# Positional DFT matmuls issued inside the attention score loop, with the position tables read in two passes

**Profiler page.** One profiled execution on the slowest core, in us unless ns is written; L12 is line 12 of the kernel. 1 busy time (PEld: TensorE's weight loads), 2 busy tenths in 40 slices (PEclk: granted clock), 3 DMA queues, 4 the chain that ended last, 5 costly groups with the idle time before them and its releaser, 6 DMA issues.

```text
span 5774.1 us, 58970 instructions; the slowest of 8 cores (5754.8 to 5774.1 us)
## 1 busy us (share of the span) xinstructions
PE 4199.0 (73%) x18022; PEld 1664.6 (29%) x18022; DVE 1992.5 (35%) x2777; ACT 1547.6 (27%) x2510; POOL 1135.7 (20%) x822
## 2 busy tenths in 40 slices
PE   0056009887979788887965667888989797887976
PEld 0033003333323232333322332323333232323332
DVE  0044003433343433333343443334333434334334
ACT  0033003232232323232221333132323323132322
POOL 0000001312221221312112001213122213213122
PEclk9987558988879797888887777879798887979888
DMA  9942982423233242424233422424242332424242
GB/s 110 133 167 88 121 116 86 160 80 145 92 118 125 84 157 86 155 75 154 78 127 129 171 88 96 155 84 155 74 159 77 132 122 88 157 85 147 75 159 87
DMA packets 150083, 678.09 MB, mean 117 GB/s; under 512 B 16209, under 2 KB 57426, under 8 KB 106450
## 3 DMA queue, kind: packets, MB, share of 16 engines
q1 hardware_dynamic: 144786, 617.96, 30.4%
q0 software_dynamic: 4992, 56.36, 8.5%
HBM read 672.96 MB, written 113.51 MB: 136 GB/s over the span
## 4 chain that ended last, share of the span: by engine, by line
PE 60%; another core or an unknown queue 9%; DVE 9%; DMA 7%; POOL 6%; ACT 5%; issue 4%; SPq 1%; DVEq 0%; ACTq 0%; POOLq 0%
PE bank L149 60%; POOL sb_r L149 3%; DVE sb_tmp L149 2%; DMA sb_wsl<-s_wmain 2%; DVE sb_st L149 2%; DMA sb_xb<-xs 2%; DVE sb_r L149 2%; POOL sb_pt L149 1%; DMA sb_xb<-s_x 1%; POOL sb_cbuf L149 1%; ACT sb_qrqt L149 1%; DVE sb_cbuf L149 1%; ACT sb_htt L149 1%; DVE sb_fxr L149 1%
## 5 line engine op out<-in xcount | busy, mean ns | idle before, releaser
L149 PE MATMUL bank<-sb_ht,sb_wsl 128*128 128x512 bf16 (+2 forms) x8640 | 1847.8, 365 | 443.6 <-DMA sb_ropet<-rope 268.1
L149 PEld LDWEIGHTS bank<-sb_ht,sb_wsl 128*128 128x128 bf16 x8640 | 778.0, 100 | 1412.0 <-issue 579.6
L149 ACT ACTIVATE sb_pt<-bank 128x512 bf16<-128x512 f32 x920 | 525.7, 599 | 448.1 <-PE bank L149 446.0
L149 ACT ACTIVATE sb_sg<-bank 128x512 bf16<-128x512 f32 x504 | 300.6, 596 | 866.2 <-PE bank L149 854.0
L149 PE MATMUL bank<-sb_tsl,sb_fxr 128*128 128x512 bf16 (+1 forms) x2112 | 475.9, 388 | 50.6 <-DVE sb_tmp L149 50.6
L149 POOL TENSOR_TENSOR sb_pt<-sb_pt,sb_masks 128x512 bf16<-128x512 bf16 x248 | 281.1, 1150 | 1114.3 <-ACT sb_pt L149 1114.0
L149 POOL TENSOR_TENSOR sb_acc<-sb_acc,sb_tmp 128x512 f32<-128x512 f32 x144 | 182.1, 1264 | 1477.9 <-DVE sb_tmp L149 1477.9
L149 DVE TENSOR_TENSOR sb_tmp<-bank,sb_sg 128x512 f32<-128x512 f32 x360 | 248.7, 691 | 566.2 <-PE bank L149 524.5
L149 ACT ACTIVATE sb_qrqt<-bank 128x512 bf16<-128x512 f32 x144 | 85.6, 595 | 1146.9 <-PE bank L149 1048.4
L149 ACT ACT_TABLE_LOAD x110 | 141.1, 1283 | 806.8 <-DVE sb_st L149 365.0
L149 DVE TENSOR_TENSOR sb_tmp<-bank,sb_esink 64x512 f32<-64x512 f32 x144 | 99.1, 688 | 720.9 <-PE bank L149 713.5
(11 more groups left out here) (101 smaller groups left out, 3557.6 us busy)
## 6 DMA issues: line engine op xcount, KB each, us to landing
sb_wsl<-s_wmain SPq DMA_DIRECT2D x306, 1152.0 KB, 6.1
sb_tsl<-dfts SPq DMA_DIRECT2D x128, 512.0 KB, 3.9
s_wmain<-wmain POOLq DMA_DIRECT2D x34, 1152.0 KB, 172.6
sb_xb<-s_x SPq DMA_DIRECT2D x72, 512.0 KB, 5.0
sb_xb<-xs SPq DMA_DIRECT2D x64, 512.0 KB, 5.0
s_ht<-sb_htt SPq DMA_DIRECT2D x18, 1024.0 KB, 4.6
sb_ropet<-rope SPq DMA_DIRECT2D x32, 512.0 KB, 6.0
sb_ht<-s_ht SPq DMA_DIRECT2D x12, 1028.0 KB, 5.9
```

The source lines that it names most:

```text
L149: ins = getattr(h, o["fn"][0])(*o["fn"][1], **o["fn"][2])
```

**Old kernel.**

| | value |
|---|---|
| time, median of 3 runs | 5778.6 us (5777.55 to 5780.0) |
| the profiled execution's own time | 5775.53 us |
| its span, slowest core | 5774.1 us (all cores 5754.8 to 5774.1) |
| mean granted TensorE clock of the cores | 0.822 to 0.824 of full speed |
| PE busy | 4199.0 us (73%) |
| DVE / ACT / POOL busy | 1992.5 (35%) / 1547.6 (27%) / 1135.7 us (20%) |
| chain that ended last | PE 60%, DVE 9%, another core or unknown queue 9%, DMA 7%, POOL 6%, ACT 5% |
| position DFT matmuls (with one other form) | x2112, 475.9 us busy |
| position table loads | x128, 512 KB each, 3.9 us to landing |

**Computes.**

```python
# per 128-query block i: 3 local key blocks and 512 context keys in one softmax with a sink
s_loc = jnp.einsum('bqkgd,bjkd->bkgqj', qb, kb).astype(jnp.float32) * scale
s_loc = jnp.where(valid, s_loc, NEG)
s_ctx = jnp.einsum('bqkgd,bckd->bkgqc', qb, k_ctx).astype(jnp.float32) * scale
p = _softmax_with_sink(jnp.concatenate([s_loc, s_ctx], axis=-1), sink_l).astype(v.dtype)
y = einsum(p[..., :3*BLOCK], vb) + einsum(p[..., 3*BLOCK:], v_ctx)

def _fourier(f):
    g = f.reshape(b, s, FOU_GROUPS, FOU_GW).astype(jnp.float32)
    y = jnp.fft.fft2(g, axes=(1, 3), norm='ortho').real

y_a = attn_fn(q, k, v) * silu(z_a); y_b = _short_conv(cb, cc, cx, conv_w_l) * silu(z_b)
y_c = _fourier(fx) * silu(z_c)
merged = gates[0]*(y_a @ w_branch[0]) + gates[1]*(y_b @ w_branch[1]) + gates[2]*(y_c @ w_branch[2])
out = merged @ w_o_l
r = _layernorm(DEEPNORM_ALPHA * x + gate * out) * ln_g_l + ln_b_l
```

**Change tried.** The separate position DFT of a latent tile is gone. Its matmuls are queued as fillers: query blocks 0 and 1 carry the P half and blocks 2 and 3 the Q half, two of the four channel groups each, into banks 6 and 7. Two fillers follow every score matmul and one follows every value matmul, until the queue of the block (34 or 32 matmuls) is empty. Scores now use two banks (4 and 5) instead of four, and the value matmul is one task behind its score instead of three. At the end of each block ScalarE copies bank 6 and VectorE bank 7 to SBUF; these copies are recorded ahead of the normalisation of the block before. Q goes to the accumulator buffers, reread as bf16. As a table is now used for two channel groups at a time, each one is loaded twice per tile. The context tile keeps the old code.

```diff
-                tunits = [(ti_, u_, tb_) for ti_ in range(NT) for u_ in range(NU2) for tb_ in range(2)] + [("p", 0, 0)]
+                tunits = [(ti_, u_, tb_) for ti_ in range(NT) for tb_ in range(2) for rep_ in range(2) for u_ in range(NU2)] + [("p", 0, 0)]
...
-                            cnt["sb"] = (cnt["sb"] + 1) % 4
+                            cnt["sb"] = (cnt["sb"] + 1) % (2 if isS else 4)
...
-                        LA = 3
+                        LA = 1 if isS else 3
+                        fl = []
+                        if isS:
+                            ftb = qb // 2
+                            fgp = [(qb % 2) * 2, (qb % 2) * 2 + 1]
+                            fstate = {}
+                            for u in range(NU2):
+                                for gi, gch in enumerate(fgp):
+                                    for sc_ in range(4):
+                                        def ffn(u=u, gi=gi, gch=gch, sc_=sc_, ftb=ftb, fstate=fstate):
+                                            if u not in fstate:
+                                                fstate[u] = take_tunit()
+                                            tt, B_tt = fstate[u]
+                                            blk = u * 4 + sc_
+                                            if ftb == 1:
+                                                blk = NBS - 1 - blk
+                                            last = (u == NU2 - 1 and sc_ == 3)
+                                            P.op("pe", lambda e: e.matmul(
+                                                banks[6 + gi][:], lhsT=fxr[:, blk, gch * 128:(gch + 1) * 128], rhs=tt[:, sc_, :],
+                                                start=(u == 0 and sc_ == 0), stop=(last and ftb == 1)), [B_fxr, B_tt], [bbuf[6 + gi]])
+                                        fl.append(ffn)
...
                         pend = []
                         for (g, n) in tasks:
                             pend.append((g, n) + emit_s(g, n))
+                            for _ in range(2):
+                                if fl:
+                                    fl.pop(0)()
                             if len(pend) > LA:
                                 emit_pv(*pend.pop(0))
+                                if fl:
+                                    fl.pop(0)()
                         while pend:
                             emit_pv(*pend.pop(0))
+                            if fl:
+                                fl.pop(0)()
+                        while fl:
+                            fl.pop(0)()
+                        if isS:
+                            for gi, gch in enumerate(fgp):
+                                if ftb == 0:
+                                    dst, B_dst = pq[:, gch, :], B_qr
+                                else:
+                                    dst, B_dst = accv[gch // 2][:, (gch % 2) * 512:(gch % 2 + 1) * 512], B_acc[gch // 2]
+                                if gi == 0:
+                                    P.op("act", act_copy(dst, banks[6 + gi][:]), [bbuf[6 + gi]], [B_dst])
+                                else:
+                                    P.op("dve", lambda e, dst=dst, gi=gi: e.tensor_copy(out=dst, in_=banks[6 + gi][:]), [bbuf[6 + gi]], [B_dst])
                         def emit_norm(obs=obs, qs=qs):
...
-                    pbs = [next_bank() for _ in range(8)]
-                    if isS:
-                        for u in range(NU2):
-                            for tb in range(2):
-                                tt, B_tt = take_tunit()
-                                for gch in range(4):
-                                    bk, bb = pbs[tb * 4 + gch]
-                                    for sc_ in range(4):
...
```

More of the change, by code:

```diff
@@ L398, in dump @@
             dbg[name] = o
-            P.dma("sp", o, ap, [B], [B_out], B)
+            Bl = B if isinstance(B, list) else [B]
+            P.dma("sp", o, ap, Bl, [B_out], Bl[0])
         def act_copy(out, in_):
@@ L719, in build_program @@
                 B_acc = [Buf(f"acc{i}") for i in range(2)]
+                accv = [a_[:].bitcast(BF16) for a_ in acc]
                 cnt = {"tmp": 0, "pt": 0, "sg": 0, "acc": 0, "sb": 0}
@@ L957, in build_program, with ffs @@
                         tasks = [(g, n) for n in range(len(chunks)) for g in range(2)]
-                        LA = 3
+                        LA = 1 if isS else 3
[21 more added lines that the diff above has]
+                                for gi, gch in enumerate(fgp):
+                                    def ffs(gi=gi, gch=gch):
+                                        P.op("pe", lambda e: e.matmul(
+                                            banks[6 + gi][:], lhsT=sprow[0:1, gch * 128:(gch + 1) * 128], rhs=altrow[0:1, :],
+                                            start=False, stop=True), [B_sprow, B_const], [bbuf[6 + gi]])
+                                    fl.append(ffs)
                         pend = []
@@ L988, in build_program @@
                         pend_norm.pop(0)()
-                    pbs = [next_bank() for _ in range(8)]
-                    if isS:
-                        for u in range(NU2):
-                            for tb in range(2):
-                                tt, B_tt = take_tunit()
-                                for gch in range(4):
-                                    bk, bb = pbs[tb * 4 + gch]
-                                    for sc_ in range(4):
[L998 to L1010, removed]
+                    if not isS:
+                        pbs = [next_bank() for _ in range(8)]
                         tt, B_tt = take_tunit()
@@ L1021, in build_program @@
                                             rhs=dftp[:, tb, sc_, :], start=(sc_ == 0), stop=(sc_ == 1)), [B_fxr, B_tt], [bb])
[L1022 to L1026, removed]
+                        for gch in range(4):
+                            bkp, bbp = pbs[gch]
+                            bkq, bbq = pbs[4 + gch]
+                            P.op("act", act_copy(pq[:, gch, :], bkp[:]), [bbp], [B_qr])
+                            P.op("dve", lambda e, gch=gch, bkq=bkq: e.tensor_copy(out=pq[:, 4 + gch, :], in_=bkq[:]), [bbq], [B_qt])
                     for gch in range(4):
                         bk, bb = next_bank()
+                        if isS:
+                            qsrc, B_qsrc = accv[gch // 2][:, (gch % 2) * 512:(gch % 2 + 1) * 512], B_acc[gch // 2]
+                        else:
+                            qsrc, B_qsrc = pq[:, 4 + gch, :], B_qt
                         P.op("pe", lambda e, bk=bk, gch=gch: e.matmul(bk[:], lhsT=cdft[:, 0, :], rhs=pq[:, gch, :], start=True, stop=False),
                              [B_const, B_qr], [bb])
-                        P.op("pe", lambda e, bk=bk, gch=gch: e.matmul(bk[:], lhsT=cdft[:, 1, :], rhs=pq[:, 4 + gch, :], start=False, stop=True),
-                             [B_const, B_qt], [bb])
+                        P.op("pe", lambda e, bk=bk, qsrc=qsrc: e.matmul(bk[:], lhsT=cdft[:, 1, :], rhs=qsrc, start=False, stop=True),
+                             [B_const, B_qsrc], [bb])
                         P.op("dve", lambda e, bk=bk, gch=gch: e.tensor_tensor(out=yc[:, gch, :], in0=bk[:], in1=zc[:, gch, :], op=ALU.mult),
@@ L1072, in build_program @@
                     if l == 0 and tix == 0:
-                        dump("mg", mg[:], [128, 8, T], BF16, B_qt)
+                        dump("mg", mg[:], [128, 8, T], BF16, [B_qt, B_qr])
                     if tix + 1 < len(tiles):
```

**Estimate beforehand.** TensorE was taken to bound attention and position DFT in the sixteen latent tiles. 92 us at full clock plus 10 us for clock falls gave 102 against 100, 35 us over sixteen tiles: 5810 us, range 5640 to 6000.

**Outcome.** The edit cost 2.4% of the run time.

The changed kernel is slower: 1.0236 times the time of the kernel before (95% interval 1.0195 to 1.0277), median 5916.0 us against 5783.6 us on the same chip. In some executions the cores of one die ran at a lower clock: the medians hold them, the ratios, which are used from here on, leave them out, and the tile times of the experiment with both moves are taken from a core of the other die. The profiled execution took 5911.1 us.

A forecast was written before the change was run, and what follows sets the result against it.

The forecast's parts named there:

- Fillers lift the clock to full speed: Attention in latent tiles: the fillers are dense work and should lift TensorE from a mean clock of 0.58 to full clock.
- The price of a task: TensorE in attention: DFT matmuls start every 0.217 us, and a change between the two matmul shapes costs 0.10 us.
- 18 us for a query block: Each query block: 11.4 us of matmuls, 2.2 us of shape changes, 1.4 us of mask waits, 3 us tail; 73 us for four.
- A wait of 2.5 us at blocks 2 and 3: First value matmul of blocks 2 and 3: delayed about 2.5 us each by the late normalisation behind the copy of bank 7.
- The attention output 16 us behind the last filler, with 4 us of matmuls to fill the last 12: After block 3: two normalisations in a row put ya some 16 us behind the last filler, about 4 us of matmuls filling 12.
- The clock falls at the idle stretches, about 10 us a tile: Idle stretches of a latent tile: the clock falls three or four times, at about 2 to 3 us each, 10 us.
- The look-ahead as a tail of some 3 us and 1.4 us of mask waits in each block: Each query block: about 1.4 us of mask waits, and a 3 us tail where one task of look-ahead leaves exponentials bare.

The follow-up runs named there:

- the experiment with both moves: Changed kernel with the normalisation of the block before recorded ahead of the copies and a look-ahead of three tasks; fastest execution 5413.8 us, 0.938 of the kernel before.

**Why the prediction was right in direction, and which of its terms were too small.**

The change made the kernel 2.4% slower (5916 us; the forecast was 5810 us with a range of 5640 to 6000, and slower with a chance of 0.50 against 0.42 for faster). The forecast loss was 35 us, the measured one some 136 us. Per latent tile the stretch from the first score matmul to the first use of the attention output went from 100.4 to 108.7 us, where the forecast had about +2. A forecast of +2 in 100 made of terms this rough could as well have come out on the other side: the direction was part luck, while the mechanism behind it was the right one.

**The main cause.** The interleaving itself, with the position DFT's matmuls issued as fillers between those of attention, works: with its two side effects removed the stretch takes 77.3 us, 23 us less than before. The side effects take more than that back. The first and larger is the order of VectorE's list. VectorE takes its instructions in the order in which they were recorded, and the change put the copy of a filler bank ahead of the normalisation of the previous query block. That copy can't start before the block's fillers are done, so the normalisation is late by a block, its two output banks stay occupied, and TensorE waits: 20.0 us a tile against 1.6 before. With only that order turned round, the kernel took 0.9705 times the time of the kernel before instead of 1.0236, and 19.9 us a tile came back. The Trainium skill's page "PSUM — Partial Sum Buffer", in "Engine vs sequencer instructions", calls the queues of ScalarE and VectorE strict FIFO. By that rule, a ready normalisation can't pass a copy that waits, and the trace agrees: VectorE sat idle for 18 us ahead of the copy with the normalisation behind it.

**The second cause.** The change also cut the look-ahead of the value matmul from three tasks to one and the score banks from four to two. With the look-ahead of three put back, and the two banks kept, the changed kernel took 0.9883 times the time of the kernel before, and 12.6 us a tile came back. Put into the kernel before, look-ahead of one and two banks cost 11.9 us a tile. The two costs are nearly separate: 19.9 and 12.6 us alone, 31.4 us when both are removed. 31.4 - 23.1 is the loss of 8.3 us a tile, and 16 times that is 133 us.

Step by step:

- *Fillers lift the clock to full speed.* Right. In the middle of a block the granted clock was 1.00 (2.4 GHz), where attention in the kernel before had a mean of 0.58. The Trainium skill's page "TensorE: Matmul & The Clock Gate", in "What's actually happening", names two states of the gated clock, 1.2 and 2.4 GHz. The rows of the changed kernel agree: 1.00 among the fillers, 0.50 behind a wait (1226.60 to 1232.00 us). A stretch of another run does not: with the copies swapped, core 5 read 0.81 over 13 us of back-to-back matmuls 0.26 us apart, and there the measurement decides.
- *The price of a task.* By the forecast's prices a task with its fillers takes five matmul slots of 0.217 us and two changes of shape of 0.10 us, 1.28 us. Measured 1.29 us.
- *18 us for a query block.* Measured 18.7 us for block 1 (1201.12 to 1219.87), the one without a wait for a normalisation and at full clock. Block 0 took 23.0 us, its matmuls at half clock from the first mask wait to about 1188.6 us.
- *A wait of 2.5 us at blocks 2 and 3.* The step that failed: the place and the kind of wait were right, the size was half, and one part of the mechanism was missing. Measured 4.95 us each. The forecast started VectorE's copy at the last filler. It starts at the end of the block, because it waits for ScalarE's copy of the other bank, which writes a buffer recorded under the same name and stands behind the last exponential. With the two copies swapped the waits were 2.45 and 0.72 us.
- *The attention output 16 us behind the last filler, with 4 us of matmuls to fill the last 12.* Too small as well. It was ready 18.7 us behind (1266.6 to 1285.3), with 11.0 us idle (0.91, 4.75 and 5.37 us) where the forecast left 8. The copy of bank 7 was again late for the same reason. TensorE reached its first use of the output only at 1287.8 us, because ten of the matmuls that were to fill the gap stood behind the last of these waits.
- *The clock falls at the idle stretches, about 10 us a tile.* Right, as far as an estimate from the rows goes. Without its waits block 1 took 16.6 us; blocks 0, 2 and 3 took 19.4, 19.0 and 18.5 us without theirs, 7.1 us more. The 16 matmuls behind block 3 took 6.8 us, where 16 times 0.217 us is 3.5. Together that is some 10 us in this tile. The 0.58 that the forecast read as the clock after a wait is the mean of the whole attention stage; a block behind such a wait ran at 0.50 in the kernel before. With the normalisation ahead of the copies, 5.4 us a tile came back beyond the waits.
- *The look-ahead as a tail of some 3 us and 1.4 us of mask waits in each block.* Both right in block 1: the tail was 3.2 us (1216.66 to 1219.87), the mask waits 1.01 and 0.36 us. What the forecast didn't do was to ask what the look-ahead cost as a separate choice: 12.6 us a tile, more than the whole loss. My first explanation of the result, VectorE's order alone, repeated that and allowed it 4 us at most.
- *The reread tables.* 256 loads of 512 KB instead of 128, 745 MB moved instead of 678. They cost nothing that shows: a load landed in 3.5 us (3.9 before), TensorE had no wait for a table in the stretch, and the remainder of the tile took 159.8 us against 159.9.

In numbers, for this tile: the forecast was 102 us to the first use of the output, the measurement 109.6 (1178.14 to 1287.76), 7.6 more. Twice 2.45 us are missing at blocks 2 and 3. At the end, from the last filler to that first use, it was 21.2 us, of which 3.3 are clock (6.8 less 3.5), so 1.9 us over the forecast's 16. That makes 6.8 us; the rest lies within the roundings of the other terms.

**What to carry to other kernels.**

When work is woven into a loop, the copies that empty its banks join the queues of other engines: look at what stands behind each of them, and record what is ready first. A late instruction in a strictly ordered queue costs its own wait and that of all behind it, here 20 us a tile with no added work. Change one thing at a time when a restructuring also touches look-ahead and buffer counts: here a gain of 23 us a tile was hidden by 20 us of order and 13 us of look-ahead, and undoing either would have shown it.

**What I had not expected of the hardware.**

The idle time is not the whole cost of a wait. In the kernel before, look-ahead of one with two score banks added 5.1 us a tile of waits, but 11.9 us of time; the mean granted clock of a tile's stretch fell from 0.73 to 0.65. In the changed kernel 5.5 us fewer waits for masks and exponentials and 3.0 us fewer for the normalisation (8.7 in all) gave 12.6 us. And a clock that had fallen at a wait of 4.95 us came back among the fillers (matmuls 0.43 us apart until about 1232, 0.22 us apart from then), while in the kernel before the alternation of score and value matmuls stayed at 0.50 for a whole query block of 15.4 us, 12.6 us of it without a wait. The windows view shows the first matmuls behind the wait in the changed kernel, and that block of the kernel before:

```profile
1226.60:1232.00 5.40, 5.40 (x12) 1.18 (x12) 1.34 (x2) 1.19 (x2) 0.00 (x0) 0.50 0.15 42
```

```profile
1182.50:1197.90 15.40, 13.64 (x29) 2.58 (x28) 7.33 (x7) 8.04 (x14) 4.51 (x4) 0.50 0.00 1
```
